# A two-group transformer layer: attention of the latent tiles moved into one-tile merge units, groups of 1, 3, 3 and 2 tiles, and another layout of the gate matrix

## The chip, the cores and the metric

The kernel runs on one core of a Trainium2 chip. The metric is the device time in microseconds of one launch. The kernel before takes 4637.36 us (median of three runs, 4629.52 to 4639.0). The execution that was profiled took 4641.09 us, of which 4639.4 us lie between its first and its last instruction.

## The reference, cut to what matters

One layer is applied to 128 context tokens (the "prompt", one tile of 128 rows) and to 1024 latent tokens (eight tiles), nine tiles in all, with shared weights; all numbers are float32.

```
h   = rms_norm(x, g_norm1) * (1 + sc1) + sh1
y_m = mLSTM of h, both directions          (128, 512) per tile
y_c = chunked spatial MLP of h             (128, 512)
y_a = attention                            (128, 512): 8 heads of 64 columns
      prompt: over the 128 prompt keys;  latent: window of 3 tiles + 128 cached keys
x   = x + g1 * ( sum over 3 branches of sigmoid(h @ w_merge + b) * (y_branch @ w_branch) ) @ w_out
h2  = rms_norm(x, g_norm2) * (1 + sc2) + sh2
q   = h2 @ w_peer_q;  per token and head (8 heads): top 16 x top 16 key pairs -> 16 of 16384 experts
x   = x + g2 * sum over the 128 picked experts of softmax weight * gelu(u_e . h2) * v_e
y   = rms_norm(x, g_final)
```

## The kernel before, in words

The program has stages: modulation and projections (to about 740 us of the span), the mLSTM (to 885), `attend` (to 1011), and `tail`, which holds everything else.

**`attend`** runs attention for the first GT = 3 tiles (8 heads of the prompt tile against 128 keys, 16 heads of latent tiles 1 and 2 against 512) and, between the heads, the normalised and gated mLSTM output of all nine tiles (`squares`, `mixed`). It also prefetches the first weights of `tail`.

**The units of `tail`.** The nine tiles are worked in groups (`GROUPS`), here three of three. For a group there are 24 `merge` units (for one block of 128 output columns and one branch: 8 products against `w_merge`, 4 against `w_branch`), 8 `out` units (`w_out`) and 16 `query` units (`w_peer_q`); 144 in all, in the order of `weight_units()`. The first three merge units of the next group stand between a group's out and query units. Each unit's weights are loaded anew for each group into a ring of W = 5 slots by SyncE (SP), which goes through the units in order: it waits until unit d is done, loads unit d+5, and then does whatever else is tied to unit d (loads of states and score rows, stores). The matmuls of a unit have one block of 128x128 weights and as many columns as the group has tokens, 384 before. ScalarE (ACT) makes the sigmoids, VectorE (DVE) the products.

**Late attention.** The remaining 48 heads (latent tiles 3 to 8) run in the 24 merge units of group 0, two in each. For a head u: `at_scores` (PE), `at_softmax` (DVE), `at_exp` (ACT), `at_turn` (PE, four transposes), `at_turned` (ACT), `at_values` (PE).

**Experts.** `pick` (DVE) finds 16 experts for 128 tokens and one head. Four tiles (`DENSE`, 1 to 4) use all experts: for each of 128 chunks of 128 experts ("steps", after the units) PE makes u-products (`turn_u`, `dots_of`) and v-products (`values`), and GpSimd (POOL) multiplies by a gate matrix (`weigh`). That matrix is built in 128 `batches` of four tokens each (`hot_rows`, `hot_cols`, `gates`, `gate_rows`) while the units run, and goes through memory (`T["g"]`): ACT stores it in 32 parts `gbuf`, SP loads it back in 32 parts (`load_g`), a half for eight steps. Five tiles (`GATHER`: 0, 5, 6, 7, 8) fetch only their experts: 256 gathers each (128 of u, 128 of v; 1280 in all, "rows"), each 512 KB by an indirect DMA from POOL into a ring of R = 8; DVE uses each by one instruction (`dot` or `add_row`).

**Order by tables.** `pick_slot` says beside which unit a pick stands, `share_slot` when a dense tile's weights are ready, `dots_in` how many rows DVE uses beside each unit; the sum of the last, N0 = 142, are used before the steps begin. After the units, rows and steps are tied together by `step_rows`: DVE adds the result of step v after row FIRST_ADD + v * (1280 - FIRST_ADD) / 128, where FIRST_ADD = N0 + 50 (so 8.5 rows for a step), and POOL does `weigh` at matching rows. `values` wait for `weigh` of a whole group of GC = 4 steps. Picks for tiles 6, 7 and 8 stand among the rows 264 to 972, one every 26 rows (`pick_rows`).

Of the kernel before, what the change touches and what calls it, by code (L numbers as in the profile page):

```python
# [22 lines left out]
ALU = mybir.AluOpType  # L23
# [914 lines left out]
def attend(nc, T, keep):  # L938

    with nc.cleanup_on_exit(), ExitStack() as ctx:  # L940
# [25 lines left out]
        win_in = [sem(f"at_win_in{u}") for u in range(2)]  # L966
        q_in = [sem(f"at_q_in{u}") for u in range(GT)]
# [8 lines left out]
        NH = GT * AH  # L976
        turns = [(4, "m", 0), (6, "m", 1), (8, "m", 2), (10, "a", 0), (12, "m", 3), (14, "m", 4), (16, "m", 5), (18, "a", 1),
                 (20, "m", 6), (22, "m", 7), (NH, "m", 8), (NH, "a", 2)]
        turn_of = {(kind, n): q for q, (_, kind, n) in enumerate(turns)}
        width = lambda u: P if u < AH else 4 * P  # L980
        mask = lambda u: (keep.win_mid[:, 2 * P:3 * P], win_first, keep.win_mid)[u // AH]

        @block.sync
        def _(sp):
# [3 lines left out]

            sp.dma_start(ck[:], T["cache_k"][0, 0].rearrange("s k d -> s (k d)")).then_inc(small_in, 16)
            sp.dma_start(cv, T["cache_v"][0, 0].rearrange("s k d -> s (k d)")).then_inc(small_in, 16)  # L990
            sp.dma_start(sink, T["sink"].to_broadcast([P, AH])).then_inc(small_in, 16)
            sp.dma_start(qat[0], T["qat"][0]).then_inc(q_in[0], 16)
            sp.dma_start(keep.win_mid, T["const_window"][3]).then_inc(win_in[0], 16)
            sp.dma_start(og[0][:], T["og"][0]).then_inc(og_in[0], 16)
            sp.dma_start(gm[:], T["g_mlstm"].rearrange("a h n -> a (h n)").to_broadcast([P, MIX])).then_inc(gm_in, 16)
            sp.dma_start(og[1][:], T["og"][1]).then_inc(og_in[1], 16)
            sp.dma_start(qat[1], T["qat"][1]).then_inc(q_in[1], 16)
            sp.dma_start(win_first, T["const_window"][0]).then_inc(win_in[1], 16)
            sp.dma_start(qat[2], T["qat"][2]).then_inc(q_in[2], 16)
# [5 lines left out]
            for i in range(GT):  # L1005
                load_states(sp, T, keep, 0, i)
            sp.dma_start(keep.keyr, T["peer_keys"][0].rearrange("h a k d -> k (h a) d")).then_inc(keep.keys_in, 16)
            for a in range(2):
                sp.dma_start(keep.qat[a], T["qat"][GT + a]).then_inc(keep.q_in[a], 16)
# [3 lines left out]
            for m in range(4, TILES):  # L1013
                sp.wait_ge(gain_done, m - 1)
                sp.dma_start(og[m % 2][:], T["og"][m]).then_inc(og_in[m % 2], 16)
                if m >= 6:
                    store(m - 3)
            for m in range(TILES - 3, TILES):
                store(m)
            for u in range(2):  # L1020
                sp.wait_ge(stored[u], 16 * 3)

        @block.gpsimd
        def _(pool):
# [3 lines left out]
            for m in range(TILES):  # L1028
                pool.wait_ge(og_in[m % 2], 16 * (m // 2) + 16)
                if m > 0:  # L1030
                    pool.wait_ge(ym_done, m)
                nc.gpsimd.tensor_tensor(gain[:], gm[:], og[m % 2][:], ALU.mult).then_inc(gain_done, 1)
                pool.wait_ge(ms_done, m + 1)
                nc.gpsimd.tensor_tensor(rstd[:], ms[:], half[:], ALU.pow).then_inc(rstd_done, 1)

        @block.tensor
        def _(pe):
            pe.wait_ge(small_in, 48)
            for k in range(AKV):
                tr = nc.tensor.transpose(ps_t[0][0:AD, k * P:(k + 1) * P], ck[:, k * AD:(k + 1) * AD], ident[:])  # L1040
            tr.then_inc(ckt_t, 1)

            def scores(u):
                t, h = u // AH, u % AH
                if h == 0:
                    pe.wait_ge(q_in[t], 16)
                if u >= 3:
                    pe.wait_ge(top_done, u - 2)
                q, kv = qat[t][:, h * P:(h + 1) * P], h // (AH // AKV)
                if t == 0:  # L1050
                    mm = nc.tensor.matmul(ps_s[u % 3][:, 0:P], q, kat[:, kv, 0:P], start=True, stop=True)
                else:
                    if u == AH:
                        pe.wait_ge(ckt_out, 1)
                    nc.tensor.matmul(ps_s[u % 3][:, 0:P], q, ckt[:, kv, :], start=True, stop=True)
                    mm = nc.tensor.matmul(ps_s[u % 3][:, P:4 * P], q, kat[:, kv, (t - 1) * P:(t + 2) * P], start=True, stop=True)
                mm.then_inc(s_done, 1)

            def turn(u):
                pe.wait_ge(pr_done, u + 1)  # L1060
                if u == 0:
                    pe.wait_ge(ckt_out, 1)
                if u >= 2:
                    pe.wait_ge(pt_done, u - 1)
                for b in range(width(u) // P):
                    tr = nc.tensor.transpose(ps_t[u % 2][:, b * P:(b + 1) * P], pr[u % 2][:, b * P:(b + 1) * P], ident[:])
                tr.then_inc(pt_t, 1)

            def values(u):
                t, h = u // AH, u % AH  # L1070
                kv, nb = h // (AH // AKV), width(u) // P
                pe.wait_ge(pt_done, u + 1)
                if h == 0 and t > 0:
                    pe.wait_ge(ya_done, t)
                for b in range(nb):
                    v = va[:, 0, kv * AD:(kv + 1) * AD] if t == 0 else cv[:, kv * AD:(kv + 1) * AD] if b == 0 else va[:, t + b - 2, kv * AD:(kv + 1) * AD]
                    mm = nc.tensor.matmul(ps_o[:, h * AD:(h + 1) * AD], pt[u % 2][:, b * P:(b + 1) * P], v, start=(b == 0), stop=(b == nb - 1))
# [13 lines left out]
            for u in range(NH + 1):  # L1091
                if u + 2 < NH:
                    scores(u + 2)
                if u < NH:
                    turn(u)
                if u >= 1:
                    values(u - 1)
                for q, (at, kind, n) in enumerate(turns):
                    if at == u:
# [3 lines left out]
        def _(act):  # L1103
# [3 lines left out]
            def turned(u):  # L1107
                act.wait_ge(pt_t, u + 1)
                if u >= 2:
                    act.wait_ge(o_done, u - 1)  # L1110
                nc.scalar.copy(pt[u % 2][:, 0:width(u)], ps_t[u % 2][:, 0:width(u)]).then_inc(pt_done, 1)

            def out(q, kind, n):
                act.wait_ge(y_t, q + 1)
                if kind == "m" and n >= GT + 2:
                    act.wait_ge(stored[n % 2], 16 * ((n - GT) // 2))
                if n >= GT:
                    into = ymt[n % 2][:].rearrange("p (k n) -> p k n", k=4)
                else:
                    into = keep.states[:, n, 12 if kind == "m" else 16:16 if kind == "m" else 20, :]  # L1120
                nc.scalar.copy(into, ps_y[q % 2][:].rearrange("p (k n) -> p k n", k=4)).then_inc(y_out, 1)

            for u in range(NH + 1):
                if u < NH:
                    act.wait_ge(top_done, u + 1)
                    if u >= 2:
                        act.wait_ge(pt_t, u - 1)
                    at = (u // AH) % 2 * AH + u % AH
# [1406 lines left out]
```

## Time and profile before

| what | value |
|---|---|
| median of three runs | 4637.36 us |
| profiled execution, and its span | 4641.09 us, 4639.4 us |
| TensorE (PE) busy | 4069.0 us, 88% of the span |
| VectorE (DVE) busy | 3055.6 us, 66% |
| GpSimd (POOL), ScalarE (ACT) busy | 1853.7 us (40%), 1065.6 us (23%) |
| bytes moved by DMA | 1134.98 MB, 245 GB/s over the span |

The engines work at the same time, so these shares don't add up. No engine's total decides: the stages have different limits, and the program is read stage by stage, by cutting the span where one kind of unit ends and the next begins.

### The profile page before, as it was taken

What the parts mean: (1) busy time and instruction counts of PE and PEld (TensorE: products, weight loads), DVE (VectorE), ACT (ScalarE), POOL (GpSimd) and SP (SyncE); (2) the same over time, 40 slices, a digit from 0 to 9 for tenths busy, and PEclk for the clock granted to TensorE, in tenths of its full rate; (3) what the DMA queues carried; (4) which work ended last, traced back from release to release, by engine and by line L of the source; (5) the groups of instructions that cost most, each with busy time, mean ns of one, the idle gap of its engine ahead of it and who ended that gap; (6) DMA issues with size and microseconds to landing.
All of it is one profiled execution on the core that took longest, in us unless ns stands there. A gap on an engine that the chain in (4) does not pass through costs nothing.

```text
span 4639.4 us, 42665 instructions
## 1 busy us (share of the span) xinstructions
PE 4069.0 (88%) x13326; PEld 2216.4 (48%) x13326; DVE 3055.6 (66%) x6574; ACT 1065.6 (23%) x2384; POOL 1853.7 (40%) x1519
## 2 busy tenths in 40 slices
PE   7799995889999988789885998989889988999993
PEld 1455555666655555556452443444434443444441
DVE  0111114843334986688566888999889988998798
ACT  0111111334411155567571110111101100111110
POOL 0000000000000024115015777777777777678784
PEclk9899996869999999899897999999989998999996
DMA  7311102622246359558459999999999999999996
GB/s 275 146 51 50 51 35 63 201 78 71 69 129 203 109 194 349 180 177 320 144 188 357 371 343 338 352 373 352 342 349 353 369 341 329 359 374 393 381 383 245
DMA packets 557069, 1134.98 MB, mean 245 GB/s; under 512 B 44348, under 2 KB 305980, under 8 KB 551744
## 3 DMA queue, kind: packets, MB, share of 16 engines
q0 software_dynamic: 187312, 680.61, 38.9%
q1 hardware_dynamic: 354584, 408.99, 26.6%
q10 hardware_dynamic: 14976, 43.00, 2.4%
q8 instruction: 94, 1.54, 0.1%
q14 instruction: 103, 0.84, 0.1%
HBM read 1048.12 MB, written 84.33 MB: 244 GB/s over the span
## 4 chain that ended last, share of the span: by engine, by line
PE 22%; DVE 22%; POOL 13%; DMA 9%; issue 9%; ACT 2%; SPq 1%; DVEq 0%; ACTq 0%; POOLq 0%
POOL late L1711 11%; DVE tl_acc L2264 6%; DMA late<-in_peer_u,ids 5%; PE tl_ps L1809 4%; PE tl_ps L1879 4%; DVE late L2257 4%; PE tl_ps L1984 3%; PE tl_ps L1970 2%; PE tl_ps L1852 2%; PE tl_ps L1827 2%; PE tl_ps L1930 2%; DMA late<-in_peer_v,ids 1%; DMA s_sc<-tl_route_or_g 1%; POOL big L1723 1%; DMA big<-in_peer_u 1%
## 5 line engine op out<-in xcount | busy, mean ns | idle before, releaser
L1711 POOL DMA_INDIRECT late<-in_peer_u,ids x640 | 851.0, 1330 | 871.6 <-DVE late L2257 650.2
L1984 PE MATMUL tl_ps<-big 128*128 128x512 f32 x2048 | 947.0, 617 | 149.8 <-POOL big L1723 145.3
L1711 POOL DMA_INDIRECT late<-in_peer_v,ids x640 | 758.1, 1185 | 422.0 <-DVE tl_acc L2264 251.9
L2264 DVE SCALAR_TENSOR_TENSOR tl_acc<-late,big,tl_acc 128x1024 f32<-128x1024 f32 x640 | 862.1, 1347 | 96.9 <-DMA late<-in_peer_v,ids 43.0
L2257 DVE SCALAR_TENSOR_TENSOR late<-late,tl_h2g 128x1024 f32<-128x1024 f32 x640 | 812.8, 1304 | 155.8 <-DMA late<-in_peer_u,ids 152.0
L1970 PE MATMUL tl_ps<-big 128*128 128x512 f32 x2048 | 904.1, 594 | 0.0
L1984 PEld LDWEIGHTS tl_ps<-big 128*128 128x128 f32 x2048 | 403.8, 199 | 676.7 <-issue 510.0
L1970 PEld LDWEIGHTS tl_ps<-big 128*128 128x128 f32 x2048 | 381.2, 191 | 431.5 <-issue 431.5
L1809 PE MATMUL tl_ps<-big 128*128 128x384 f32 x1152 | 398.5, 497 | 6.8 <-ACT tl_route_or_g L2045 4.5
L2163 ACT COPY big<-tl_ps 128x512 f32<-128x512 f32 x256 | 138.0, 589 | 1046.6 <-PE tl_ps L1957 1046.5
L378 PE MATMUL pj_ps_z<-big,late 128*128 128x512 f32 (+2 forms) x1008 | 365.4, 521 | 8.7 <-DMA big<-in_w_in 8.0
L1809 PEld LDWEIGHTS tl_ps<-big 128*128 128x128 f32 x1152 | 216.7, 194 | 156.4 <-issue 28.6
L378 PEld LDWEIGHTS pj_ps_z<-big,late 128*128 128x128 f32 x1008 | 183.0, 193 | 194.4 <-issue 178.4
L1879 PE MATMUL tl_ps<-big 128*128 128x384 f32 x768 | 267.7, 506 | 1.4 <-ACT big L2022 1.4
L2184 ACT ACTIVATE big<-tl_ps 128x512 f32<-128x512 f32 x128 | 76.5, 597 | 786.1 <-PE tl_ps L1970 786.1
L1930 PE MATMUL tl_ps<-tl_hot_or_fin 128*128 128x128 f32 x1024 | 151.3, 303 | 101.1 <-DVE tl_hot_or_fin L2328 55.5
L2076 ACT ACTIVATE tl_hot_or_fin<-tl_hot_or_fin,big 128x128 f32<-128x128 f32 x512 | 211.0, 482 | 4.3
L1827 PE MATMUL tl_ps<-big 128*128 128x384 f32 x576 | 200.9, 492 | 8.1 <-DVE big L2205 4.7
L1930 PEld LDWEIGHTS tl_ps<-tl_hot_or_fin 128*128 128x128 f32 x1024 | 140.0, 213 | 134.9 <-DVE tl_hot_or_fin L2328 72.6
L1879 PEld LDWEIGHTS tl_ps<-big 128*128 128x128 f32 x768 | 150.2, 200 | 100.3 <-issue 12.4
L1693 POOL TENSOR_TENSOR tl_ss<-tl_ss,tl_half 128x1 f32<-128x1 f32 x9 | 12.8, 1441 | 442.3 <-DVE tl_ss L2235 442.3
L1957 PE MATMUL tl_ps<-ident,big 128*128 128x128 f32 x1024 | 137.6, 279 | 55.3 <-DMA big<-in_peer_u 55.2
(309 smaller groups left out, 4111.5 us busy)
## 6 DMA issues: line engine op xcount, KB each, us to landing
big<-in_peer_u SPq DMA_DIRECT2D x128, 512.0 KB, 7.2
big<-in_peer_v SPq DMA_DIRECT2D x128, 512.0 KB, 9.2
big<-in_w_merge SPq DMA_DIRECT2D x72, 512.0 KB, 3.9
s_g<-late ACTq DMA_DIRECT2D x32, 1024.0 KB, 6.2
tl_route_or_g<-s_g SPq DMA_DIRECT2D x32, 1024.0 KB, 22.1
late<-in_w_ada SPq DMA_DIRECT2D x12, 2048.0 KB, 7.9
big<-in_w_peer_q SPq DMA_DIRECT2D x48, 512.0 KB, 5.2
big<-in_w_branch SPq DMA_DIRECT2D x72, 256.0 KB, 4.3
```

The lines of the kernel that those rows point to most:

```text
L378: mm = nc.tensor.matmul(ps_z[j % 3][:, 0:n], ht[:, k, :], weights(k, c0, n), start=(k == 0), stop=(k == DC - 1))
L1711: nc.gpsimd.indirect_dma_start(ring[:, n % R, :], None, table[0], bass.IndirectOffsetOnAxis(ap=keep.ids[:, at:at + 1], axis=0)).then_inc(r ...
L1809: mm = nc.tensor.matmul(ps[:, j % 2, 0:GN].rearrange("p (i n) -> p i n", i=GT), wring[:, s % W, k * P:(k + 1) * P], states[:, :, k, :], st ...
L1827: mm = nc.tensor.matmul(ps[:, 2 + j % 2, 0:GN].rearrange("p (i n) -> p i n", i=GT), wring[:, s % W, D + k * P:D + (k + 1) * P], states[:, ...
L1879: mm = nc.tensor.matmul(ps[:, 4 + j % 2, 0:GN], wring[:, s % W, k * P:(k + 1) * P], merged[:, k, :], start=(k == 0), stop=(k == DC - 1))
L1930: mm = nc.tensor.matmul(ps[:, 6 + n % 2, u * P:(u + 1) * P], hot[:, n % 2, 1, u, :], hot[:, n % 2, 0, u, :], start=True, stop=True)
L1970: mm = nc.tensor.matmul(ps_a[s % 2], utt[:, s % 2, k, :], h2t[:, k, :], start=(k == 0), stop=(k == DC - 1))
L1984: mm = nc.tensor.matmul(ps_o[v % 2][:, b, :], w[:, slot, i * P:(i + 1) * P], vch[:, slot, b * 512:(b + 1) * 512], start=(c == 0), stop=(c ...
L2076: a = nc.scalar.activation(hot[:, n % 2, 1, u, :], hot[:, n % 2, 1, u, :], ACT.Relu, bias=pickt[i % 2][:, 2, t:t + 1], scale=minus[i % 2][ ...
L2163: nc.scalar.copy(dst, src).then_inc(t_out, 1)
L2257: nc.vector.scalar_tensor_tensor(out=ring[:, n % R, :], in0=ring[:, n % R, :], scalar=1.0, in1=h2g[:], op0=ALU.mult, op1=ALU.mult, accum_o ...
L2264: nc.vector.scalar_tensor_tensor(out=acc[:], in0=ring[:, n % R, :], scalar=wts[:, k:k + 1], in1=acc[:], op0=ALU.mult, op1=ALU.add).then_in ...
```

## The change

Groups become (0), (1, 2, 3), (4, 5, 6), (7, 8): the prompt tile alone is group 0, so its units have 128 columns, and the last group's have 256. There are 192 units. `attend` keeps only the prompt's 8 heads and the mLSTM outputs; all 64 latent heads run in a loop over heads around the 24 merge units of group 0, four or five merge products after each head. The tables are new: N0 is 233, so that FIRST_ADD is 283 and a step has 7.79 rows; of the dense tiles' gate batches none stands before unit 103 (before: 66). The gate matrix lies in memory as [16 blocks of eight expert rows, 128, 32, 128]: a load of 1 MB then reads one piece of 8 KB per partition where it read 16 pieces of 512 bytes, and a store writes 16 pieces of 512 bytes where it wrote one of 8 KB; the stores are issued by SP, tied to units, and no longer by ACT. After the last unit SP issues the first loads of v and u ahead of its waits and of the gate loads.

```diff
-GROUPS = ((0, 1, 2), (3, 4, 5), (6, 7, 8))
-NG, GT = len(GROUPS), len(GROUPS[0])
+GROUPS = ((0,), (1, 2, 3), (4, 5, 6), (7, 8))
+NG, GT = len(GROUPS), 3
...
-    pick_slot = ([40, 42, 44, 46, 48, 50, 52, 53] + [54, 55, 56, 57, 59, 60, 61, 62] + [63, 65, 66, 67, 68, 69, 70, 71]
+    pick_slot = ([40, 43, 46, 49, 51, 52, 53, 54] + [88, 90, 92, 94, 96, 98, 99, 100] + [101, 102, 103, 105, 106, 107, 108, 109]
...
-    share_slot = {64: 0, 73: 1, 103: 2, 112: 3}
+    share_slot = {101: 0, 110: 1, 119: 2, 149: 3}
...
-        room = {"merge": 2, "out": 1, "query": 1 + s % 2}[units[s][0]] if s < NU else 2
+        room = {"merge": 2 if units[s][1] < NG - 1 else 1 + s % 2, "out": 1, "query": 1 + s % 2}[units[s][0]] if s < NU else 2
...
+            def store_gates(q):
+                sp.wait_ge(g_out, PER * q + PER)
+                sp.dma_start(T["g"][:, :, q, :].rearrange("o p n -> p o n"),
+                             gbuf[q % 2].rearrange("p (o c) t -> p o (c t)", c=OCT)).then_inc(g_stored[q % 2], 16)
...
+                for q in gate_store_at.get(d, []):
+                    store_gates(q)
...
-                sp.dma_start(gp[:, o % 2, part].rearrange("p b c t -> p b (c t)"),
-                             T["g"][part, :, OCT * o * BLK:OCT * (o + 1) * BLK].rearrange("b p n -> p b n")).then_inc(gp_in[o % 2], 16)
-
+                sp.dma_start(gp[:, o % 2, part].rearrange("p b c t -> p b (c t)"), T["g"][o, :, part, :]).then_inc(gp_in[o % 2], 16)
+
+            sp.wait_ge(q_done, NQ * NG)
+            for s in range(GC):
+                load_v(s)
+            for q in gate_store_at.get(NU, []):
+                store_gates(q)
+            load_u(2)
+            load_u(3)
             for k in range(2):
                 sp.wait_ge(st_sc[k], 16 * TILES * PH // 2)
...
-            load_u(2)
             load_g(0, 0)
             load_g(0, 1)
-            load_v(0)
-            load_v(1)
-            load_u(3)
-            load_v(2)
-            load_v(3)
...
+            for u in range(NH):
+                if u + 2 < NH:
+                    at_scores(u + 2)
+                turning = u > AH and u % AH == 2
+                if not turning:
+                    at_turn(u)
+                if u >= 1:
+                    at_values(u - 1)
+                if turning:
+                    at_turn_y(u // AH - 1)
+                for m in range(9 * u // 2, 9 * (u + 1) // 2):
+                    merge_part(m // NPART, 0, m // NPART, m % NPART)
+                if turning:
+                    at_turn(u)
...
-                if (n + 1) % (BLK // HB) == 0:
-                    act.wait_ge(g_out, n + 1)
-                    act.dma_start(T["g"][q], gbuf[q % 2].rearrange("p c t -> p (c t)")).then_inc(g_stored[q % 2], 16)
...
-           "sc": [TILES, PH, P, 2 * P], "g": [32, P, 16 * P]}
+           "sc": [TILES, PH, P, 2 * P], "g": [16, P, 32, P]}
```

On TensorE, in the merge units of group 0, one unit and its two heads stood before as follows (L1761 and L1762 scores, L1772 turn, L1783 values, L1809 and L1827 the merge products):

```order
L1761 MATMUL tl_ps<-late 128x128
L1762 MATMUL tl_ps<-late 128x384
L1761 MATMUL tl_ps<-late 128x128
L1762 MATMUL tl_ps<-late 128x384
L1809 MATMUL tl_ps<-big 128x384 x2
L1783 MATMUL tl_ps<-late 128x64 x4
L1809 MATMUL tl_ps<-big 128x384 x6
L1772 MATMUL tl_ps<-ident,late 128x128 x4
L1827 MATMUL tl_ps<-big 128x384 x4
L1783 MATMUL tl_ps<-late 128x64 x4
L1772 MATMUL tl_ps<-ident,late 128x128 x4
```

Two heads at the same place now (L1754 and L1755 scores, L1765 turn, L1776 values, L1804 and L1808 merge products):

```order
L1754 MATMUL tl_ps<-late 128x128
L1755 MATMUL tl_ps<-late 128x384
L1765 MATMUL tl_ps<-ident,late 128x128 x4
L1776 MATMUL tl_ps<-late 128x64 x4
L1804 MATMUL tl_ps<-big 128x128 x5
L1754 MATMUL tl_ps<-late 128x128
L1755 MATMUL tl_ps<-late 128x384
L1765 MATMUL tl_ps<-ident,late 128x128 x4
L1776 MATMUL tl_ps<-late 128x64 x4
L1804 MATMUL tl_ps<-big 128x128 x2
L1808 MATMUL tl_ps<-big 128x128 x2
```

Twelve merge products of 384 columns for two heads have become nine of 128, and there are 64 such heads where there were 48.

On SP, the end of the units and the start of the steps before (`in_peer_u` and `in_peer_v` are the expert tables, `s_g` the gate matrix in memory):

```order
L1336 DMA big<-in_w_peer_q 128x8x128 x2
L1556 DMA tl_heads<-s_sc 128x256 x2
L1615 DMA big<-in_peer_u 128x1024
L1627 DMA tl_route_or_g<-s_g 128x16x128 x2
L1621 DMA big<-in_peer_v 128x1024 x2
L1615 DMA big<-in_peer_u 128x1024
L1621 DMA big<-in_peer_v 128x1024 x2
L1647 DMA big<-s_mod 128x1024
```

The same place now (L1543 is a store of gates, L1620 a load of them):

```order
L1543 DMA s_g<-late 128x16x128
L1306 DMA big<-in_w_peer_q 128x8x128 x3
L1543 DMA s_g<-late 128x16x128
L1614 DMA big<-in_peer_v 128x1024 x4
L1543 DMA s_g<-late 128x16x128
L1608 DMA big<-in_peer_u 128x1024 x2
L1620 DMA tl_route_or_g<-s_g 128x2048 x2
L1639 DMA big<-s_mod 128x1024
```

Stores of 16 pieces of 512 bytes per partition now stand among SP's weight loads, and the first v and u come ahead of the gate loads.

## Rows read from the trace of the kernel before

**Rows 1.** Busy time by stretch: us busy and instructions of each engine, clock, DMA share, GB/s
```profile
886.00:1011.00 125.00, 97.87 (x346) 72.21 (x346) 69.29 (x162) 33.60 (x88) 20.52 (x19) 0.50 0.43 123
1011.00:1317.00 306.00, 304.86 (x1372) 202.88 (x1372) 107.03 (x255) 143.70 (x230) 0.10 (x1) 0.99 0.25 72
1317.00:1497.00 180.00, 167.62 (x548) 96.25 (x548) 76.05 (x306) 21.06 (x48) 11.81 (x11) 0.98 0.63 200
1497.00:1700.00 203.00, 182.87 (x604) 110.81 (x605) 174.82 (x846) 58.77 (x139) 0.00 (x0) 0.95 0.34 102
1700.00:1757.00 57.00, 50.48 (x161) 26.24 (x160) 41.02 (x70) 32.34 (x85) 32.62 (x28) 0.94 1.00 382
1757.00:1799.00 42.00, 34.18 (x133) 22.46 (x132) 32.88 (x52) 21.76 (x54) 13.54 (x10) 0.92 0.90 295
1799.00:1978.00 179.00, 139.11 (x569) 96.39 (x568) 107.03 (x363) 97.59 (x259) 47.67 (x37) 0.85 0.68 239
1978.00:2252.00 274.00, 253.94 (x1002) 158.54 (x1002) 201.39 (x646) 190.04 (x492) 75.77 (x57) 0.99 0.66 233
2252.00:2422.00 170.00, 134.68 (x576) 92.02 (x575) 121.80 (x432) 98.28 (x258) 24.46 (x17) 0.89 0.54 179
2422.00:2540.00 118.00, 56.59 (x161) 32.20 (x162) 72.02 (x54) 25.96 (x57) 60.54 (x54) 0.71 0.94 350
2540.00:4570.00 2030.00, 1878.38 (x4984) 876.87 (x4983) 1785.94 (x2836) 214.33 (x381) 1525.39 (x1218) 0.96 0.96 358
4570.00:4640.00 70.00, 3.80 (x9) 1.33 (x7) 54.03 (x53) 0.00 (x0) 18.83 (x20) 0.54 0.43 160
```

**Rows 2.** Chain of waits in a merge unit of group 0: start us, us, what
```profile
1107.30 3.93 PE tl_ps L1809 x12
1111.66 2.58 PE tl_ps L1827 x8
1117.46 1.49 PE tl_ps L1809 x4
1119.78 3.93 PE tl_ps L1809 x12
```

**Rows 3.** Timeline of TensorE, gate batches beside a merge unit: start us, us, what
```profile
2162.87 2.05 PE L1930 MATMUL tl_ps<-tl_hot_or_fin 128*128 128x128 f32 x16 [1.71 <-DVE tl_hot_or_fin L2328]
2164.76 5.33 PE L1809 MATMUL tl_ps<-big 128*128 128x384 f32 x16
```

**Rows 4.** Chain of waits in a step: start us, us, what
```profile
2605.12 0.87 PE tl_ps L1957 x8
2605.99 6.87 PE tl_ps L1970 x16
2612.86 6.87 PE tl_ps L1984 x16
```

**Rows 5.** Chain of waits around a pick on VectorE: start us, us, what
```profile
2674.14 0.27 DVE tl_pk_v L1233
...
2682.78 0.17 DVE ids L1290
```

**Rows 6.** Costliest groups of the page: the rows' two VectorE instructions (busy us, mean ns)
```profile
L2264 DVE SCALAR_TENSOR_TENSOR tl_acc<-late,big,tl_acc 128x1024 f32<-128x1024 f32 x640 | 862.1, 1347 | 96.9 <-DMA late<-in_peer_v,ids 43.0
L2257 DVE SCALAR_TENSOR_TENSOR late<-late,tl_h2g 128x1024 f32<-128x1024 f32 x640 | 812.8, 1304 | 155.8 <-DMA late<-in_peer_u,ids 152.0
```

**Rows 7.** Waits, 2540 to 4570 us: line waited for, us in total, times, longest
```profile
PE tl_ps L1984 <- POOL big L1723: 145.3, 24, 13.9
```

**Rows 8.** Timeline of SP's DMA issues in a loaded stretch: start us, us, what
```profile
1811.32 16.39 SPq L1599 DMA_DIRECT2D s_h2t<-big  x2
1827.76 11.31 SPq L1336 DMA_DIRECT2D big<-in_w_peer_q  x1
```

**Rows 9.** Waits of ScalarE, 1799 to 1978 us
```profile
ACT tl_route_or_g L2045 <- DMA s_sc<-tl_route_or_g: 34.2, 9, 7.1
```

**Rows 10.** The page's queue of the gathers: packets, MB, share of 16 engines
```profile
q0 software_dynamic: 187312, 680.61, 38.9%
```

More of the change, by code:

```diff
@@ L1067, in turn, with values @@
                 tr.then_inc(pt_t, 1)
[L1069 to L1077, printed above, removed]
+            def values(h):
+                kv = h // (AH // AKV)
+                pe.wait_ge(pt_done, h + 1)
+                mm = nc.tensor.matmul(ps_o[:, h * AD:(h + 1) * AD], pt[h % 2][:, 0:P], va[:, 0, kv * AD:(kv + 1) * AD], start=True, stop=True)
@@ L1090, in _ @@
             scores(1)
[L1091 to L1097, printed above, removed]
+            pe.wait_ge(small_in, 48)
+            for k in range(AKV):
+                tr = nc.tensor.transpose(ps_t[0][0:AD, k * P:(k + 1) * P], ck[:, k * AD:(k + 1) * AD], ident[:])
+            tr.then_inc(ckt_t, 1)
+            for h in range(AH + 1):
+                if h + 2 < AH:
+                    scores(h + 2)
+                if h < AH:
+                    turn(h)
+                if h >= 1:
+                    values(h - 1)
                 for q, (at, kind, n) in enumerate(turns):
-                    if at == u:
+                    if at == h:
                         turn_y(q, kind, n)
@@ L1207 @@
+            for m in range(TILES):
+                squares(m)
+                if m < AH:
+                    softmax(m)
+                if m == AH - 1:
+                    nc.vector.tensor_tensor(es[:, 0:AH], sink, top[:, 0:AH], ALU.subtract).then_inc(diff_done, 1)
+                if m >= 1:
+                    mixed(m - 1)
+            mixed_a()
+            mixed(TILES - 1)
 TOP16 = 5
@@ L1418, in tail @@
     number_of = lambda gi, j: (ND + gi) * PH + j if gi else j
-    def place(s):
-        return GROUPS[units[s][1]]
+    slot_of = {n: s for s, some in batches.items() for n in some}
+    PER = BLK // HB
+    gate_store_at = {}
+    for q in range(NBATCH // PER):
+        gate_store_at.setdefault(min(slot_of.get(PER * q + PER + 1, NU), NU), []).append(q)
+    room_of = [0, 1, 2, 0, 1, 2, 0, 1, 0]
+    turn_in = [room_of[:t].count(room_of[t]) for t in range(TILES)]
+    after = {t: next((n for n in range(t + 1, TILES) if room_of[n] == room_of[t]), None) for t in range(TILES)}
+    NPART = DC + 4
+    step_of_part = lambda m: (2 * m) // 9
     with nc.cleanup_on_exit(), ExitStack() as ctx:
```

517 lines of the change are left out of this document (245 added, 272 removed).

## The prediction

> **What bounds the kernel now.** I read first the page's engine shares (no engine is busy throughout), then busy time by stretch, cut where one kind of unit ends and the next begins [rows 1], and in each stretch the chain of waits for what ends last.
>
> - Attention and the merge units of group 0 (886 to 1317): TensorE. In the second stretch it is busy 304.86 of 306 us. In the first, 97.87 of 125 at a granted clock of 0.50, which is the 1.2 GHz level.
> - The middle (1317 to 2422) changes hands: TensorE in 1317 to 1497 (167.62 of 180), VectorE with its picks in 1497 to 1700 (174.82 of 203), the DMA engines in 1700 to 1757 (share 1.00), nobody in the query units of 1799 to 1978, where TensorE has 139.11 of 179 and the DMA engines 0.68. There ScalarE waits 34.2 us for stores of scores [rows 9].
> - The steps (2540 to 4570) have a floor on TensorE: 0.87 + 6.87 + 6.87 = 14.61 us [rows 4], 128 of them 1870 us. The stretch is 2030, so 160 are stalls, and most of them are one wait, 145.3 us of `values` for POOL's product [rows 7]. The rows themselves cost 1.30 and 1.35 us on VectorE [rows 6].
>
> **Prices used throughout.** A merge unit has 3.93 + 2.58 + 1.49 = 8.0 us of products at 384 columns; one unit comes 12.48 after the other, so two heads are 4.48 and one is 2.24 [rows 2]. 16 instructions of 384 columns take 5.33 us; 16 of 128 columns, each with its own weights, 2.05 [rows 3], so 0.333 and 0.128, near a third. I take 0.12, between 0.128 and the third. A pick holds VectorE from 2674.14 to 2682.95, with its neighbours 9.0 us [rows 5]. The gathers moved 680.61 MB in 38.9% of the span [rows 10], 2.65 us for a MB and 1.39 for a row of 512 KB.
>
> **The change, part by part** (against the profiled span, 4639.4 us; the execution is 1.7 longer, the median of the runs 3.7 shorter than the execution).
>
> *Attention and merge of group 0, 431 us now.* `attend` loses 16 of 24 heads. A head is worth 2.24 us at full clock, 4.5 at the level seen there: 36 to 72 us go, I take the middle, 52, because the work for nine tiles that VectorE (69.29) and ScalarE do between the heads stays. Left: 73. Group 0 then has 64 heads, 64 x 2.24 = 143, and 24 units of 24 instructions at 128 columns (the trace counts two for each product), 576 x 0.12 = 69; keys and outputs to be turned, 13; stalls 18, since TensorE now has 3.3 us beside each head where it had 6.2 and the chain of exponent, copy and turn has less cover (bounds 0 and 40). Sum 243. ScalarE had 143.70 for 48 heads, so at most 192 for 64: it fits. 73 + 243 = 316, **-115**.
>
> *Out 0, first merge units, query 0, 180 us.* Out units at 128 columns 18 with their chain, three merge units at 384 columns 3 x 8 + 3 = 27, query units 256 x 0.12 = 31 and 6 of waits, 37. Sum 82, **-98**.
>
> *Merge 1, out 1, first merge units of group 2, 302 us.* The 18 picks here become 4: four units 53. The other 17 carry four rows each: DMA 4 x 1.39 + 2.7 for weights and states, 8.3, taken as 8.5: 145. Out and three merge units stay DMA-bound with fewer rows, 50 and 40. Sum 288, **-14**: the rows fill what the picks leave.
>
> *Query 1, 179 us.* It loses its 24 batches: 16 x 5.33 = 85 on TensorE and 23 for the norm and transposes ahead. 108, **-71**.
>
> *Merge and out 2, 274 us.* 18 picks now, 162 on VectorE, with 50 for the units' products; 5% of waits as in 1497 to 1700, 222. Out 48. Sum 270, **-4**.
>
> *First merge units of group 3, query 2, 170 us.* Three units at 256 columns with four batches, 32; query units with 24 batches like those that took 179 before, less about half of the score waits, 160. Sum 192, **+22**.
>
> *A fourth group, new.* 21 merge units: 10 picks 90, 22 rows 30, products at 256 columns 34, VectorE's part in 32 batches 10, times 1.05: 172. Out 8 units, 14 rows: 40. Norm and transposes 18. Query: 48 rows x 1.39 = 67, 16 units x 1.8 for weights and scores, 22 for the last gate stores, 118. **+348**.
>
> The units so end 68 us later, at 2490. That is the price: weights are loaded, and each chain between stages is run, four times instead of three.
>
> *After the units, 2217 us now (2422 to the end).* What was bought: 233 rows are done where 142 were, 91 rows x 1.33 = 121 us of VectorE and 126 of DMA. Startup is 118 now, with SP stuck behind its waits while the DMA share is 0.94; with v and u first it has 50 rows, 69 us, and 6 MB of tables and gates, 16: between 70 and 118, I take 82. Steps: floor 1870 plus stalls. VectorE has 7.79 rows x 1.35 plus 0.6 of picks' and step work where it had 8.5, 481 us for a fourth of the steps against TensorE's 468, so the two are level. Stalls between 0 and 120; I take 70, as VectorE before was at 0.88 with 160. End 45 (70 now), because the last rows are nearer their steps. Sum 82 + 1870 + 70 + 45 = 2067, **-150**.
>
> The gate loads in the steps read whole 8 KB pieces; I cost that at nothing, since steps wait for POOL and not for these loads. The stores pay on SP: see the first rival.
>
> Sum: -115 - 98 - 14 - 71 - 4 + 22 + 348 - 150 = -82. Span 4557, execution 4559, in the median's frame **4555**.
>
> *A rule against this.* The 16 narrow products of rows 3 show no penalty for few columns. The Trainium skill ("TensorE: Matmul & The Clock Gate", section "Back-to-back issue gap") says that products of 128 columns, each with its weight load, come every 81 ns in a sustained stream where an isolated one takes 56. Here no row shows so large a factor.
>
> **The rivals.**
>
> *SP's gate stores become the bound (slower).* A store of gates is 2048 pieces of 512 bytes, and 20 of them stand in query 2 and group 3 among some 61 weight loads, over 508 us of my sum. What is queued behind a store is the weights of unit d+5, and TensorE waits for those. Two stores of 1024 pieces held SP 16.39 us together in a loaded stretch [rows 8]; and a plain weight load behind them 11.31, so queues that are full cost anything. With 2 us a load, 122, there are 386 left, 19.3 us a store: above that each us more costs 20. At 23.4 us the gain of 82 is gone, at 25 the time is 4555 + 20 x 5.7 = 4669. Against it: 16.39 is below the limit, and five units of weights are ahead. 10%.
>
> *The tail keeps its stalls (no change).* If `values` wait for POOL for another reason than late rows, the stalls stay at 160, 90 over my 70: 4555 + 90 = 4645, within 9 us of the median before. For it: the wait of rows 7 ends with POOL, whose order is tied to rows, and a ring of eight. Against: they are 24 waits of 6 us, as many as there are picks among the rows of the steps, so they look like rows that come late by a pick, not like a constant lag. 7%.
>
> *TensorE alone sets the tail (faster).* Steps at 14.61 without stalls, no stalls in group 0: 4555 - 70 - 18 = 4467. For it: rows a step fall by 8%. Against: VectorE and TensorE are then level, and 0.96 of DMA was taken. 15%.
>
> *Narrow products cost more (still faster, less).* A mechanism in which weights arrive no faster than they are used: 832 instructions of 128 columns (576 and 256) at 1.45 times the third of 0.325, 0.157 in place of 0.12, +31: 4586. 2.05 for 16 speaks against it. The skill's rule named above would give this. 5%.
>
> **How the numbers follow.** Forecast 63%, the rivals 10, 7, 15 and 5. Bounds of what I could not read: attend 18 either way, group 0 -18 to +22, startup -12 to +36, steps -70 to +50, the middle some 40; taken together as independent about -90 to +90. So 4455 to 4645, which holds the third and fourth rival and just reaches the second. 0.2% of the time, 9 us, is about what can be told from no change: faster than that is the forecast and two rivals, 0.83; the same 0.07; slower 0.10.
>
> **What would show each step.** The last head of `attend` at 958 or so, and heads 3.8 us apart after it; out units of group 0 at 1201; query 1 at 108 us; units ending near 2490; first `values` 82 us later; mean step 15.2 us; waits of `values` for POOL under 70 us in all. SP's gate stores in the last two groups below 19 us each. I am wrong if those stores take longer, if the middle is held by DMA where I put it on VectorE, or if the steps' waits stay at 145 with fewer rows.

## The result and the profile after

The changed kernel is slower, by 1.2%: 4692.32 us (median of four runs, 4685.91 to 4700.0) where the kernel before, run beside it, took 4638.18. The ratio is 1.0122, with a 95% interval from 1.0104 to 1.0139. The forecast was 4555, 82 us faster; the time lies outside the range.

The profiled execution has a span of 4683.1 us. These are its stretches, cut where the first product of a new kind of unit starts (columns as in [rows 1]; the last cuts, at 2586, 2680 and 4590, are where the units end and near the first and the last v-product):

```profile
886.00:980.00 94.00, 34.97 (x147) 26.04 (x148) 55.40 (x119) 16.18 (x49) 25.59 (x20) 0.56 0.59 170
980.00:1265.00 285.00, 258.51 (x1614) 212.63 (x1612) 120.04 (x314) 157.06 (x274) 0.00 (x0) 0.88 0.29 87
1265.00:1349.40 84.40, 71.31 (x407) 53.22 (x405) 37.41 (x155) 12.41 (x33) 9.14 (x9) 0.95 0.90 276
1349.40:1528.50 179.10, 169.99 (x504) 98.56 (x505) 138.86 (x395) 15.09 (x24) 87.88 (x67) 0.96 0.87 294
1528.50:1580.80 52.30, 44.63 (x97) 19.06 (x96) 30.28 (x50) 0.00 (x0) 26.90 (x23) 0.93 1.02 384
1580.80:1608.20 27.40, 26.32 (x97) 16.25 (x97) 26.99 (x41) 4.97 (x9) 12.36 (x8) 1.00 0.91 284
1608.20:1729.40 121.20, 99.41 (x352) 61.99 (x353) 90.01 (x346) 16.37 (x40) 42.40 (x34) 0.92 0.88 299
1729.40:1955.90 226.50, 201.49 (x786) 128.74 (x787) 188.74 (x860) 134.50 (x342) 0.00 (x0) 0.97 0.38 109
1955.90:2005.10 49.20, 48.49 (x163) 25.37 (x161) 7.53 (x12) 29.96 (x81) 0.00 (x0) 1.00 0.64 195
2005.10:2040.30 35.20, 25.21 (x128) 22.04 (x128) 22.77 (x37) 14.79 (x37) 4.35 (x3) 0.81 0.50 155
2040.30:2225.40 185.10, 140.84 (x546) 96.58 (x546) 96.77 (x341) 96.98 (x258) 27.64 (x21) 0.84 0.59 181
2225.40:2416.20 190.80, 157.55 (x763) 137.70 (x764) 141.69 (x513) 122.77 (x317) 30.84 (x22) 0.90 0.63 186
2416.20:2471.30 55.10, 41.15 (x147) 23.62 (x146) 37.02 (x42) 31.71 (x84) 21.20 (x17) 0.85 0.90 314
2471.30:2586.00 114.70, 85.31 (x450) 75.39 (x451) 80.93 (x74) 65.25 (x180) 68.17 (x56) 0.87 1.05 363
2586.00:2680.00 94.00, 47.55 (x145) 24.76 (x143) 58.63 (x107) 16.30 (x28) 46.83 (x37) 0.77 0.95 359
2680.00:4590.00 1910.00, 1831.80 (x4935) 859.68 (x4936) 1619.80 (x2665) 213.97 (x380) 1418.22 (x1123) 0.98 0.94 353
4590.00:4683.00 93.00, 26.59 (x59) 11.22 (x57) 76.23 (x71) 0.00 (x0) 37.56 (x35) 0.66 0.58 222
```

Row by row against the forecast (us; v-products from 2690.3 to 4619.3):

| part | forecast | measured | miss |
|---|---|---|---|
| `attend`, to the first merge product | 73 | 94 | +21 |
| merge units of group 0 | 243 | 285 | +42 |
| out 0, merge 1 (first), query 0 | 82 | 84 | +2 |
| merge 1, out 1, merge 2 (first) | 288 | 259 | -29 |
| query 1 | 108 | 121 | +13 |
| merge and out 2 | 270 | 276 | +6 |
| merge 3 (first), query 2 | 192 | 220 | +28 |
| merge, out and query of the new group | 348 | 361 | +13 |
| last unit to first v-product | 82 | 104 | +22 |
| first to last v-product | 1940 | 1929 | -11 |
| end | 45 | 64 | +19 |
| span | 4557 | 4683 | +126 |

Two rows stand out, and the trace says what ends the waits there.

**Group 0.** The waits of TensorE, and the table loads of ScalarE in that stretch (us in total, times, longest; then busy us and mean ns):

```profile
PE tl_ps L1765 <- ACT late L2102: 26.5, 14, 2.6
```
```profile
L2015 ACT ACT_TABLE_LOAD x24 | 30.8, 1283 | 0.4
...
L2095 ACT ACT_TABLE_LOAD x23 | 29.5, 1283 | 0.4
```

The 26.5 us are seven waits of 1.19 and seven of 2.59 us. ScalarE loads its table (the values by which it works out a function) for each gate's sigmoid (L2015) and again for the next head's exponent (L2095), and TensorE, with nine products of 128 columns for two heads where it had twelve of 384, comes to the next transpose before the copy is there. A longer wait is at the heads where a turned output is copied too. There the gate and both of its loads stand between that copy and the next exponent; from the timeline of ScalarE (start us, us, what):

```profile
1052.63 1.28 ACT L2015 ACT_TABLE_LOAD   x1
1053.92 0.37 ACT L2015 ACTIVATE tl_gate<-tl_ps,tl_bm 128x128 f32<-128x128 f32 x1
1054.31 1.28 ACT L2095 ACT_TABLE_LOAD   x1
1055.61 0.72 ACT L2095 ACTIVATE late<-late 128x512 f32<-128x512 f32 x1
```

TensorE around the same wait, in stretches of 3 us:

```profile
1054.00:1057.00 3.00, 0.44 (x2) 0.00 (x0) 0.55 (x1) 2.97 (x6) 0.00 (x0) 0.99 1.14 293
1057.00:1060.00 3.00, 2.96 (x14) 3.00 (x15) 1.35 (x5) 1.90 (x5) 0.00 (x0) 0.50 0.90 358
...
1069.00:1072.00 3.00, 3.00 (x11) 1.92 (x11) 1.40 (x3) 1.58 (x4) 0.00 (x0) 0.50 0.00 0
1072.00:1075.00 3.00, 3.00 (x19) 2.88 (x19) 0.36 (x3) 0.91 (x3) 0.00 (x0) 0.67 0.00 0
```

The granted clock goes to 0.50 (1.2 GHz) after the wait and comes back only near 1074, though TensorE is busy all the time. Three of the seven long waits are followed by such a stretch of some 17 us, the other four by one of 3 to 4 us. Over the stretch the mean clock is 0.88: by an estimate from it, 12% of 285 us, 34 us of work at full clock, are lost beside the 26.5 of waiting. Without both the 285 would be 225.

**Query 2.** One round of its chain of waits (start us, us, what):

```profile
2112.10 6.68 PE tl_ps L1859 x16
2118.78 0.46 PE tl_ps L1877 x4
2119.26 0.38 ACT tl_route_or_g L2045
2119.67 6.67 DMA s_sc<-tl_route_or_g
2126.41 0.38 ACT tl_route_or_g L2045
...
2127.76 1.29 ACT tl_hot_or_fin L2071 x4
...
2129.47 1.26 ACT tl_hot_or_fin L2076 x3
...
2130.82 2.04 PE tl_ps L1910 x8
...
2134.15 2.05 PE tl_ps L1910 x8
2136.20 6.58 PE tl_ps L1859 x16
```

A head has scores of three tiles and there are two buffers. The third copy waits 6.67 us for the first one's store, the gate batch is queued behind that copy on ScalarE, and TensorE's batch, and behind it the next query unit, wait for ScalarE. A round is two units and 24 us.

### The profile page after: what moved, and what is told of

Read it like the earlier page. It is cut to its first block, busy times and chain, and to the rows that moved or that the text cites. A ratio compares the mean times of both kernels' runs of the same rounds, so it can differ in the third digit from the quotient of the medians.

```text
span 4683.1 us, 44631 instructions
## 1 busy us (share of the span) xinstructions
PE 4076.8 (87%) x14158; PEld 2322.1 (50%) x14158; DVE 3035.3 (65%) x6614; ACT 1075.4 (23%) x2428; POOL 1881.5 (40%) x1519
## 4 chain that ended last, share of the span: by engine, by line
PE 36%; DVE 19%; DMA 9%; issue 7%; POOL 5%; ACT 2%; SPq 0%; ACTq 0%; DVEq 0%; POOLq 0%
PE tl_ps L1983 9%; PE tl_ps L1969 8%; POOL late L1704 4%; PE tl_ps L1804 4%; DVE late L2257 4%; PE tl_ps L1859 4%; DVE tl_acc L2264 3%; DMA late<-in_peer_u,ids 3%; DMA s_g<-late 2%; PE tl_ps L1832 2%; PE tl_ps L1808 2%; PE tl_ps L1910 2%; DMA s_sc<-tl_route_or_g 2%; PE tl_ps L1776 1%; DMA big<-in_w_branch 1%
## 5 line engine op out<-in xcount | busy, mean ns | idle before, releaser
L1704 POOL DMA_INDIRECT late<-in_peer_v,ids x640 | 778.8, 1217 | 676.4 <-DVE tl_acc L2264 488.9
L1983 PE MATMUL tl_ps<-big 128*128 128x512 f32 x2048 | 924.2, 605 | 101.6 <-POOL big L1716 98.8
L1969 PE MATMUL tl_ps<-big 128*128 128x512 f32 x2048 | 903.7, 594 | 0.0
L2264 DVE SCALAR_TENSOR_TENSOR tl_acc<-late,big,tl_acc 128x1024 f32<-128x1024 f32 x640 | 849.4, 1327 | 77.6 <-DMA late<-in_peer_v,ids 25.1
L2257 DVE SCALAR_TENSOR_TENSOR late<-late,tl_h2g 128x1024 f32<-128x1024 f32 x640 | 800.0, 1292 | 125.0 <-DMA late<-in_peer_u,ids 122.4
L1983 PEld LDWEIGHTS tl_ps<-big 128*128 128x128 f32 x2048 | 396.1, 194 | 612.5 <-issue 496.5
L1969 PEld LDWEIGHTS tl_ps<-big 128*128 128x128 f32 x2048 | 380.7, 191 | 431.3 <-issue 431.3
L1804 PE MATMUL tl_ps<-big 128*128 128x384 f32 (+2 forms) x1536 | 428.1, 432 | 27.9 <-DMA big<-in_w_branch 19.7
L1804 PEld LDWEIGHTS tl_ps<-big 128*128 128x128 f32 x1536 | 285.8, 207 | 142.6 <-issue 19.1
L1859 PE MATMUL tl_ps<-big 128*128 128x384 f32 (+2 forms) x1024 | 270.5, 422 | 16.0 <-DMA big<-in_w_peer_q 14.6
L2341 DVE TENSOR_TENSOR late<-late,tl_ps 128x1024 f32<-128x1024 f32 x128 | 155.7, 1217 | 114.6 <-PE tl_ps L1983 114.5
L1859 PEld LDWEIGHTS tl_ps<-big 128*128 128x128 f32 x1024 | 180.5, 199 | 91.2 <-DMA big<-in_w_peer_q 15.2
L1808 PE MATMUL tl_ps<-big 128*128 128x384 f32 (+2 forms) x768 | 210.4, 415 | 3.4 <-DVE tl_gate L2207 2.9
```

The lines of the kernel that those rows point to most:

```text
L1704: nc.gpsimd.indirect_dma_start(ring[:, n % R, :], None, table[0], bass.IndirectOffsetOnAxis(ap=keep.ids[:, at:at + 1], axis=0)).then_inc(r ...
L1804: mm = nc.tensor.matmul(into, wring[:, s % W, k * P:(k + 1) * P], states[g][:, :, k, :], start=(k == 0), stop=(k == DC - 1))
L1808: mm = nc.tensor.matmul(into, wring[:, s % W, k * P:(k + 1) * P], states[g][:, :, (12, 8, 16)[br] + k - DC, :], start=(k == DC), stop=(k = ...
L1859: mm = nc.tensor.matmul(ps[:, 4 + j % 2, 0:SIZE[g] * P], wring[:, s % W, k * P:(k + 1) * P], mixed_of[g][:, k, :], start=(k == 0), stop=(k ...
L1969: mm = nc.tensor.matmul(ps_a[s % 2], utt[:, s % 2, k, :], h2t[:, k, :], start=(k == 0), stop=(k == DC - 1))
L1983: mm = nc.tensor.matmul(ps_o[v % 2][:, b, :], w[:, slot, i * P:(i + 1) * P], vch[:, slot, b * 512:(b + 1) * 512], start=(c == 0), stop=(c ...
```

## The experiments

Theory: the two losses above, not the grouping itself, keep the changed kernel slow, and they are separate. The rival: the chains are too long for narrow units whatever ScalarE does, and what one stage wins the next gives back. Ratios are to the kernel before, beside which each was run. The edits are shown shortened, with slices and repeated places left out.

| run | median, us | ratio | interval |
|---|---|---|---|
| changed kernel | 4692.32 | 1.0122 | 1.0104 to 1.0139 |
| e1: tanh in group 0 | 4637.9 | 1.0015 | 0.9997 to 1.0032 |
| e2: three score buffers | 4650.21 | 1.0035 | 1.0018 to 1.0052 |
| e3: early x1 | 4678.01 | 1.0107 | 1.0063 to 1.0151 |
| e4: old layout | 4689.37 | 1.0118 | 1.0091 to 1.0146 |
| e5: tanh in seven units | 4664.68 | 1.0048 | 1.0031 to 1.0064 |
| e6: x1 with the query units | 4706.89 | 1.0150 | 1.0127 to 1.0172 |
| e7: before, tanh | 4641.1 | 1.0003 | 0.9991 to 1.0015 |
| e8: before, three buffers | 4622.17 | 0.9967 | 0.9949 to 0.9985 |
| e9: later finish | 4691.76 | 1.0135 | 1.0112 to 1.0159 |
| e10: e1 and e2 | 4590.93 | 0.9906 | 0.9885 to 0.9927 |
| e11: e10 and e9 | 4592.35 | 0.9911 | 0.9893 to 0.9930 |
| e12: e8 again, beside e10 | 4609.91 | 0.9950 | 0.9932 to 0.9968 |

### e1: no table loads in group 0

```diff
-nc.scalar.activation(gate, ps, ACT.Sigmoid, bias=bm)             # L2015
+nc.scalar.activation(gate, ps, ACT.Tanh, scale=0.5, bias=bmh)    # bmh = 0.5 * bm; group 0 only
-nc.vector.tensor_tensor(into, gate, y, ALU.mult)
+nc.vector.scalar_tensor_tensor(out=into, in0=gate, scalar=1.0, in1=y, op0=ALU.add, op1=ALU.mult)
+nc.vector.tensor_scalar(gate1, gate1, 0.5, None, ALU.mult)       # once, for the prompt
```

> The changed kernel with the sigmoid of group 0's merge gates written as 0.5 + 0.5 tanh(z/2): ScalarE uses Tanh, VectorE multiplies by (tanh + 1), and the row gate1 of the prompt is halved. The question is whether ScalarE then still loads a table between the gates and the exponents of the heads. Theory A: the 24 + 23 table loads (1.28 us each) are what TensorE waits for in group 0 (26 us of 285 without matmuls), and after the longer waits the granted clock stays at 0.50 for a while (mean 0.88, worth 34 us). Both go: merge units of group 0 from 285 to about 230 us at a clock near 1.0, whole time 50 us less, about 4642. Rival B: the chain of a head (softmax on VectorE, exponent, copy) is simply too long for 4.5 products of 128 columns; then waits and clock remain and only a few us go, 4675 to 4692.

The group's stretch now (from 980, its units having begun at 973, to the first out units), and the one table load left, which belongs to the next group's first sigmoid:

```profile
980.00:1211.00 231.00, 230.96 (x1595) 185.04 (x1595) 120.24 (x314) 92.93 (x222) 0.00 (x0) 1.00 0.40 118
```
```profile
L2020 ACT ACT_TABLE_LOAD x1 | 1.3, 1283 | 0.0
```

TensorE is busy 230.96 of 231 us at a clock of 1.00, and the merge units take 227.3 us instead of 285.2. The run shows more than the trace could: the 58 us are the waits and the clock together, and exponent and tanh need no load between them. The Trainium skill ("ScalarE: Activation LUTs", section "What ACT_TABLE_LOAD costs") gives a load about 1283 ns, which the rows show to the digit, and a drain of some 1380 ns with it. No such drain shows here: in the changed kernel ScalarE stood 0.02 us before each of the 47 loads of the group, and 0.01 us behind 36 of them; behind the other eleven, all ahead of a gate, it waited for TensorE's product.

### e5: where the waits sit

```diff
+by_tanh = lambda g, j: g == 0 and j % 3 == 0 and 3 <= j <= 21    # the other 17 keep the sigmoid, their product doubled
```

> The changed kernel with the tanh form of the gate in only 7 of group 0's 24 merge units, those whose gate stands where TensorE waits for the copy of a turned output (units 3, 6, 9, ... 21); the other 17 keep the sigmoid and its table loads. In the changed kernel TensorE waits 7 times 2.59 us at those places and 7 times 1.19 us elsewhere, and the granted clock falls to 0.50 only after the waits of 2.59. Theory A (the long waits and the clock that falls after them): the 2.59 us waits shrink and the clock stays at 1.0; the merge units of group 0 take 230 to 238 us (285 with all sigmoids, 227 with none), so that 7 of 24 gates carry most of the gain, and the time is about 40 to 50 us less than 4692. Rival B (each table load costs alike): 7/24 of the gain, about 17 us, group 0 at 268.

Group 0 took 250.7 us, between the two. The seven waits of 2.59 us are gone and the seven of 1.19 are all there. But the clock was not at 1.0 throughout:

```profile
980.00:1250.00 270.00, 260.02 (x1643) 205.12 (x1643) 128.48 (x324) 137.71 (x259) 1.37 (x1) 0.94 0.39 117
```

After the wait that ended at 1033.7 the products ran at half speed to about 1045. So theory A was wrong on one point: a wait of 1.19 us can bring the clock down too. Three of the seven did, for some 10 us each, and four did not. 8.3 us of waits and some 15 of clock (6% of 270, 16 us) make the 23 between 250.7 and 227.3. Seven of 24 gates carry 34.5 of the 58 us, so loads do not cost alike. The two times are of single profiles, which differ by 10 to 20 us in this stage (see the end); the medians say the same, 0.0074 of the 0.0107 that e1 took off the ratio, where 7/24 would be 0.0031.

### e7: the same cure on the kernel before

The edit is that of e1 in the kernel before, whose group 0 has three tiles (gate1 is halved for tiles 0 and 1 and doubled again for tile 3).

> The kernel before with the tanh form of the gate in its group 0, as a control: there 24 units also switch tables, but each head has twelve products of 384 columns for two heads beside it, and TensorE was busy 304.86 of 306 us at a clock of 0.99. Theory A: nothing waits there, so group 0 stays at 303 within 3 us and the time within 5 of the kernel before. Rival B: ScalarE's table loads cost in any arrangement; then 10 us or more go.

No change, 1.0003, and the merge units of group 0 at 302.7 us (303.4 without). The kernel before has as many loads there (1011 to 1317 us), and TensorE's waits for ScalarE come to 1.0 us in all:

```profile
L2016 ACT ACT_TABLE_LOAD x24 | 30.8, 1283 | 0.4
L2098 ACT ACT_TABLE_LOAD x23 | 29.5, 1283 | 0.4
```
```profile
PE tl_ps L1783 <- ACT late L2105: 1.0, 2, 0.8
```

The same table loads cost nothing under products of 384 columns. That is the cover which the change took away.

### e2 and e8: three buffers for score rows

```diff
+sc = [sc_old[:, 0, :], sc_old[:, 1, :], keep.spare[:, 6 * P:8 * P]]
-if o >= 2: act.wait_ge(st_sc[o % 2], 16 * (o // 2))
+if o >= 3: act.wait_ge(st_sc[o % 3], 16 * (o // 3))
```

> The changed kernel with three buffers for the score rows that ScalarE stores, in place of two. Theory A: in query 2 each pair of units runs a loop of 23 us (score products, copy, wait for the store of the row two before, 6 us, then the gate batch queued behind that wait on ScalarE, for which TensorE waits). With three buffers a head of three tiles never waits for its own stores: query 2 from 185 to about 150 us, query 3 a little shorter, whole time 35 to 45 us less, about 4652. Rival B: the batches' own work on ScalarE and VectorE sets the pace; then query 2 stays within 10 us of 185 and the time within 10 of 4692.

Query 2 took 138.1 us instead of 185.1, and the time went down by 0.9%. ScalarE's waits for score stores in that stretch, 42.4 us in ten waits in the changed kernel, are now:

```profile
ACT tl_route_or_g L2046 <- DMA s_sc<-tl_route_or_g: 0.9, 2, 0.5
ACT big L2046 <- DMA s_sc<-big: 0.5, 1, 0.5
```

> The kernel before with three buffers for score rows, as in the changed kernel's run. Theory A: query 1 of before runs the same loop (179 us with 24 batches, the same as the changed kernel's query 2 with 185); with three buffers it takes about 140, as the changed kernel's did (138), and the whole is 35 to 45 us shorter, about 4590 to 4600: then the loop was there all along and I should have carried its price over in full. Rival B: in before other waits take its place, under 15 us.

The direction held and the size did not: query 1 of the kernel before went from 179.3 to 155.3 us (151.0 in e12), and the whole by 0.3 to 0.5%, not 0.8. The loop was there before the change; of its price 24 to 28 us could be had in that stretch. Other waits grew in its place: TensorE waited 22.7 us for VectorE's rows of the gate batches, where it had waited 9.0.

### e3, e6, e9: the way from the last unit to the steps

```diff
 # e3: gate2, gfin and x1g loaded ahead of the wait for g_stored
 # e6: gate2 and x1g loaded with query unit 4 of the last group, gfin as in e3's place before
-if k == ROWS - 1: finish(gi, ...)                # row 255 for the prompt
+if n == ROWS - 1 + 24: finish(0, acc[:], x1g)    # e9, and POOL's part likewise; later ones as before
```

> The changed kernel with SP's three loads for the first finish (two rows and x1 of the prompt) ahead of its wait for the stores of gates. Theory A: after the units VectorE stands until x1 arrives (2637), because the load is behind the wait for the last store of gates, which took 28 us to land; the loss is about 25 us of rows, so first v-products come 15 to 20 us earlier and the time is 4672 to 4677. Rival B: the gate loads, still behind that wait, set the first v-products; then the rows come earlier and the time stays within 5 of 4692.

> The changed kernel with x1 of the prompt and the row gate2 loaded with the last group's fifth query unit, so that the first finish after the units waits only for the last row (gfin), which stays where it is. The run that moved the three loads ahead of the stores' wait took only 8 us off VectorE's stand, since SP was held 13 us in its u loads and the load needed 19 more to land. Theory A: the order of POOL's products among the rows sets the first v-products, so VectorE's stand of 24 us is on the path; it shrinks to under 8 (gfin) and the first v-products come 10 to 20 us earlier; time 4672 to 4682. Rival B: the first v-products wait for gates and v anyway; no change beyond 5 us.

> The changed kernel with the first finish (of the prompt) 24 rows later: after row 279 in place of row 255, and POOL's part of it likewise. In the changed kernel VectorE stands 24 us at row 256 for x1, and the two runs that loaded x1 earlier only put the wait for the last row (18 us, it can be loaded only when the gate batches are over) in its place. Theory A: this stand is what makes the first v-products late, since POOL's products for the first four steps have places among rows 267 to 285; with the finish later v-products begin 80 to 88 us after the last unit (104) and the time is 15 to 24 us less than 4692. Rival B: the loads of gates, which SP begins 38 us after the units' end, set the beginning; then v-products begin at 98 us or more and the time moves by less than 8.

In the changed kernel VectorE stood 23.9 us for x1 after the units. In e3 it stood 16.0, since the load, issued earlier, took 18.7 us to land among the gathers; in e6, where x1 was there in time, it stood about as long for the next thing, the last row:

```profile
DVE tl_acc L2282 <- DMA tl_hot_or_fin<-in_g_final: 18.4, 1, 18.4
```

Neither began its v-products earlier (104.0 and 106.2 us after the last unit, 104.3 without), and e6's ratio is even 0.3% above that of the changed kernel (the intervals overlap), which I can't explain by it. e9 has no such stand and began them 94.0 us after the last unit, not 80 to 88: TensorE and VectorE now waited for loads that were late themselves, at a DMA share of 1.03. Of the 10 us won 8.5 were lost in the steps (1937.5 us where 1929.0 were), and the time did not change; but other versions, whose finish stands where it did, have steps of 1931.5 to 1944.0, so the 8.5 alone can be chance. Clearer is e11 beside e10, the same without the later finish and with the wait for the iota in its old place: the beginning was 83.4 us where it was 111.0, and the steps 1953.8 where they were 1932.0. So theory A is right that VectorE's stand is on the way to the first v-products, and wrong on what it is worth: most of what was won there came due in the steps. That this is because DMA is what all share in this stretch is argued, not shown.

### e4: the old layout of the gate matrix

```diff
-sp.dma_start(T["g"][:, :, q, :].rearrange("o p n -> p o n"), gbuf[q % 2].rearrange(...))
+sp.dma_start(T["g"][q], gbuf[q % 2].rearrange("p c t -> p (c t)"))    # and load_g as before the change
```

> The changed kernel with the gate matrix in the layout of before: SP's store writes one 8 KB piece per partition, its load reads 16 pieces of 512 bytes. Theory A: the 512-byte stores cost only in the last one, on the way to the steps (28 us to land); it lands in about 10, first v-products come 15 to 20 us earlier, the loads of small pieces in the steps are hidden as before the change; time 4670 to 4680. Rival B: the new layout pays in the steps, whose DMA share is 0.94; small loads then cost 1 us each and more on the same queues, and the time rises to 4700 to 4720.

No difference from the changed kernel (1.0118 and 1.0122). The last store landed in 7.9 us where it took 28.0 with pieces of 512 bytes, but SP was then held elsewhere (15.7 us in one load) and the steps began 110.3 us after the last unit. The layout makes no difference that these runs can tell.

### e10 to e12: both cures

> The changed kernel with both cures, the tanh form in all of group 0 and three buffers for score rows. If the two losses are separate (theory A), they add: ratio 1.0122 less 0.011 and 0.009, about 0.992 of the kernel before, some 4600. If the units that are won are given back by later stages that are bound by DMA (rival B), the ratio stays near 1.000.

> The same with the first finish 24 rows later, and with VectorE's wait for the iota moved behind group 0 (its only users there are picks and gate batches). Expected by theory A: 15 to 20 us from the finish and 4 to 6 from the start of the merge units, 0.987 of the kernel before, about 4575 to 4580; by rival B of the later finish: as the run without it.

> The kernel before with three score buffers, once more, beside the mended versions of the changed kernel on one chip: 0.9967 as measured, 0.995 to 0.9985. If the changed kernel with both cures is faster than this, the new grouping is worth something once its two losses are gone; if not, the gain of those versions is that of the buffers alone.

The cures add: 0.0107 and 0.0087 from 1.0122 make 0.9928, measured 0.9906. e10 beats the kernel before, and it beats the kernel before with three buffers (0.9950), and the two intervals don't touch. Tanh gave the kernel before nothing (e7). So the change as a whole, grouping, tables and order of SP together, is worth about 0.4%, 19 us, when its two losses are gone. The first of them came with the change: e1 alone brings the time back to that of the kernel before (1.0015). The second was there before; in the changed kernel its cure is worth 0.9%, in the kernel before 0.3 to 0.5%. e11 adds nothing to e10. Its merge units began at 971, where those of the versions with the wait for the iota began at 971 to 980, so that wait was not what delayed them.

## Why the prediction was wrong, step by step

- **Group 0, the first failure.** "Stalls 18", bounded at 40, "ScalarE: it fits". The busy sum fitted (157 of 285). What failed is that I compared sums and not the chain of one head, where a table load stands between a gate and the next exponent; and I bounded the waits alone, not what they do to the clock. Waits and clock are 60.5 us (26.5 measured, 34 estimated from the clock), of which 18 were in the sum: +42. e1 and e7 show it.
- **Query 2, the second.** "Less about half of the score waits" had no ground: the change does not touch them, and batches stand in these units as they did in the 179 us of before. They cost 42.4 us on ScalarE [rows 9: 34.2]. e2 takes 47 us out of this stretch. With first merge units the miss is +28.
- **`attend`.** Its chain ends at 962, 76 us after its start, near the 73. The 18 us to the first merge product, in which SP finishes stores and then loads, I did not count: +21. In the other profiles of the changed kernel with or without the cures (e1 to e6, e9 to e11) the merge units began 5 to 9 us sooner, so a part of the miss belongs to this profile alone. What exactly decides there stays open (e11 excludes the iota as the main thing).
- **After the units.** Startup +22: DMA share 0.95 over it, so the 85 us of transfers that I had were a floor and not a forecast. The end +19: VectorE still had rows and then four finishes after the last v-product, 63.8 us as in the kernel before (65.6); "nearer their steps" changed nothing.
- **Query 1 and the new group, +13 each.** In query 1 the sum had no wait for weights; TensorE stood 14.3 us for those of one unit, which SP loaded after three stores of states that held it 24.6 us. In the merge units of the new group TensorE waited nine times 3.4 to 3.9 us for VectorE's rows of the gate batches; what held those up I have not traced.
- **Right.** The units at 128 columns (82 and 84 us, and group 0 with 227 us under TensorE in e1 where my sum without stalls was 225): the rival of dear narrow products is out. The steps: 1929 for 1940, with waits of `values` for POOL of 98.8 us in 18, 31.1 of them the first one, so 67.7 for "under 70"; the rival with stalls as before is out. Merge 1 to merge 2 came 29 us better; with a DMA share of 0.87 in the 179 us it seems that transfers ran under the picks, where I had set them one after the other, but no run tests it.
- **The slower rival** named SP's gate stores. Query 2 and the new group have 21, and they held SP 38.0 us in all, half a microsecond for most and 11 at most; no product there stood for weights that were queued behind one, and e4, with the other layout, has the same time. But the stores did cost by another way, their landing: three in the last query units took 25 to 44 us, and ScalarE, which has two gate buffers, waited for one to come free, and TensorE's batch for ScalarE (waits of ScalarE from 2416 to 2592 us, of TensorE from 2471 to 2586):

```profile
ACT late L2089 <- DMA s_g<-late: 32.0, 4, 16.0
```
```profile
PE tl_ps L1910 <- ACT tl_hot_or_fin L2076: 21.4, 2, 16.7
```

  The sum had 22 us "for the last gate stores", and these units took 115 us for 118, so this is no part of the miss. It is still there in e10 (22.8 us), and no run tried to take it away. The sign that I gave 10% came by mechanisms that I had not named.
- **The range.** I added the bounds as if independent. Nine of eleven misses are on the same side: most parts were priced near their floor.

## What to carry to other kernels

When a change makes an engine's work beside a chain shorter, price the chain of one round on the other engines, table loads and buffer waits included, before the sums; here a chain that was free under 12.5 us for two heads became the bound under 7. A wait on TensorE costs more than itself when the clock falls after it. Sigmoids that alternate with exponents can be had as tanh, and as many buffers as a round has stores (three for three tiles) took the stores' latency off the path.

## What the runs showed of the hardware

The clock did not come back at once, nor after the same time. In e10 and e11 the merge units of group 0 began at 0.50 with TensorE busy 10 of every 10 us, and rose near 994 in the one and near 1019 in the other:

```profile
980.00:990.00 10.00, 10.00 (x36) 7.48 (x35) 1.69 (x4) 2.47 (x6) 0.00 (x0) 0.50 0.10 27
990.00:1000.00 10.00, 10.00 (x62) 8.58 (x61) 4.50 (x11) 3.48 (x8) 0.00 (x0) 0.82 0.19 54
```
```profile
1000.00:1010.00 10.00, 10.00 (x38) 7.62 (x37) 3.21 (x8) 1.94 (x4) 0.00 (x0) 0.50 0.27 79
1010.00:1020.00 10.00, 10.00 (x43) 8.29 (x42) 2.67 (x10) 1.99 (x7) 0.00 (x0) 0.57 0.00 0
1020.00:1030.00 10.00, 10.00 (x75) 8.38 (x74) 6.21 (x16) 3.33 (x9) 0.00 (x0) 1.00 0.38 107
```

That made the same units 236.5 and 249.1 us where e1 had 227.3; with all table loads, the profiles of the changed kernel, e2, e3, e4, e6 and e9 have 279 to 302. Differences of 10 to 20 us between single profiles of this stage say nothing of an edit; the 58 us of e1 are beyond them.
